# Issuing half of the cached value pages from SyncE instead of GpSimd during the chunk chain

### What does this kernel compute?

```python
def fox_sample(q, k, v, logf, past_k, past_v, past_logf):
    ...
    p = jax.nn.softmax(jnp.concatenate([s_past, s_new], axis=-1), axis=-1)
    o = (jnp.einsum('bhqk,bkhd->bqhd', p[..., :p_len].astype(past_v.dtype), past_v)
         + jnp.einsum('bhqk,bkhd->bqhd', p[..., p_len:].astype(v.dtype), v))
...
past_v = cache_v[l][page_table].reshape(n_seq, n_pages * PAGE_SIZE, B_HEADS, B_HEAD_DIM)
```

```python
    def step(s, inp):
        r_t, d_t, k_t, v_t, kk_t, a_t = inp
        sa = jnp.einsum('bhij,bhj->bhi', s, kk_t)
        s = (s * d_t[:, :, None, :] - sa[..., None] * (kk_t * a_t)[:, :, None, :]
             + v_t[..., None] * k_t[:, :, None, :])
        return s, jnp.einsum('bhij,bhj->bhi', s, r_t)
```

### What was edited?

The first eight turns stay with POOL. From turn 8 on, POOL issues only buffers 0 to 3 of each turn, and SP buffers 4 to 7, in groups of turns placed between its other loads. SP's pages count on one semaphore, and TensorE waits for all four of a turn before the first. Everything else stays.

```diff
+SP_PAGES = 8
...
+        value_in = sem("value_in")
...
+            ids = buf("ids_row")[0:1, :].bitcast(I32)
+            value_rows = cache_v.rearrange("l n s h d -> (l n) s (h d)")
+
+            def value_pages(first, last):
+
+                for r in range(first, last):
+                    four = [sp.value_load(ids[:, RING * r + 4 + i:RING * r + 5 + i], min_val=0, max_val=POOL - 1) for i in range(4)]
+                    for j, page in enumerate(four, 4):
+                        sp.wait_ge(page_free[j], NS * PAGES // RING + r + 1)
+                        load(pages[:, j, :], value_rows[ds(page, 1), :, :].rearrange("o p d -> (o p) d"), value_in)
+
             sp.wait_ge(phase_end, 3 * (PRE + 1))
+            value_pages(SP_PAGES, SP_PAGES + 2)
             late_weights("u0B0", "u0B1")
...
                 gate_rows_of(0, q)
+            value_pages(SP_PAGES + 2, SP_PAGES + 8)
             sp.wait_ge(wkv_ready, 1)
             store(new_wkv_sample.rearrange("l b h (e i) j -> (l b h e) (i j)", e=2), buf("wkv"))
+            value_pages(SP_PAGES + 8, SP_PAGES + 10)
             sp.wait_ge(wkv_ready, 2)
...
             sp.wait_ge(krows_out, NT * 16)
+            value_pages(SP_PAGES + 10, SP_PAGES + 13)
             full(sp, "st3")
             for u in range(4):
                 halves = wov[:, :, 256 * u:256 * (u + 1)].rearrange("p (c a) n -> p c a n", c=NC)
                 for a in range(2):
                     load(first_wo(u)[:, :, a, :], halves[:, :, a, :], first_wo_in)
+            turn = SP_PAGES + 13
             for q in range(3, 16):
+                last = min(NS * PAGES // RING, SP_PAGES + 13 + 3 * ((5 + 2 * q) // 3) // 4)
+                value_pages(turn, last)
+                turn = max(turn, last)
                 read(sp, up_job(0, q - 3))
                 gate_rows_of(0, q)
...
+            value_pages(turn, NS * PAGES // RING)
             late_weights("wq0_1")
...
-            for past, cache in enumerate((cache_k, cache_v)):
+            turns = NS * PAGES // RING
+            for cache, count, done, ahead in ((cache_k, turns, 0, RING), (cache_v, SP_PAGES, turns, RING),
+                                              (cache_v, turns - SP_PAGES, turns + SP_PAGES, 4)):
...
+                with pool.Fori(0, count) as g:
+                    for half in range(0, ahead, 4):
+                        four = [pool.value_load(ids[:, ds(g * RING + done % turns * RING + half + i, 1)], min_val=0, max_val=POOL - 1)
+                                for i in range(4)]
+                        for j, page in enumerate(four, half):
+
+                            pool.wait_ge(page_free[j], g + (1 + done))
+                            pool.dma_start(pages[:, j, :], rows_of[ds(page, 1), :, :].rearrange("o p d -> (o p) d"))\
+                                .then_inc(page_loaded[j], 16)
...
                     j = pg % RING
-                    pe.wait_ge(page_loaded[j], 16 * (32 + 4 * n + pg // RING + 1))
+                    turn = 4 * n + pg // RING
+                    if j < 4 or turn < SP_PAGES:
+                        pe.wait_ge(page_loaded[j], 16 * (32 + turn + 1))
+                    else:
+                        pe.wait_ge(value_in, 64 * (turn - SP_PAGES + 1))
                     mm(vo, scores[:, :, n * PAGES + pg], pages[:, j, :],
                        start=0 < pg < 4, stop=pg >= PAGES - 4).then_inc(page_free[j], 1)
```

### Where does the old version spend its time?

One profiled execution on the slowest core, in us unless ns is written; L12 is line 12 of the kernel. 1 busy time (PEld: TensorE's weight loads), 2 busy tenths in 40 slices (PEclk: granted clock), 3 DMA queues, 4 the chain that ended last, 5 costly groups with the idle time before them and its releaser, 6 DMA issues.

```text
span 2576.6 us, 32164 instructions
## 1 busy us (share of the span) xinstructions
PE 2049.6 (80%) x10414; PEld 852.9 (33%) x10414; DVE 1671.8 (65%) x3941; ACT 293.1 (11%) x645; POOL 1424.9 (55%) x1559
## 2 busy tenths in 40 slices
PE   4999999889889987678888678887766666767665
PEld 3444444534445667322233123332111111111111
DVE  3389998855543435866665786665877876657642
ACT  2112222322111111011000101000000000000000
POOL 0233332223333302767777776777776777777774
PEclk7999999989999988799999999999999999999898
DMA  7476776578577626999999999999999999999997
GB/s 271 129 262 227 256 259 213 191 261 295 181 232 238 227 84 229 345 382 398 402 385 367 373 375 340 397 398 355 378 352 352 348 357 354 370 352 380 351 364 272
DMA packets 264204, 792.53 MB, mean 308 GB/s; under 512 B 33272, under 2 KB 64732, under 8 KB 263544
## 3 DMA queue, kind: packets, MB, share of 16 engines
q0 software_dynamic: 191008, 680.63, 71.9%
q1 hardware_dynamic: 73056, 110.08, 12.4%
HBM read 779.50 MB, written 11.09 MB: 307 GB/s over the span
## 4 chain that ended last, share of the span: by engine, by line
POOL 38%; issue 14%; DMA 2%; DVE 2%; another core or an unknown queue 2%; PE 1%; PEld 0%; PEldq 0%; ACT 0%; POOLq 0%; DVEq 0%; ACTq 0%
POOL arena L967 38%; DMA arena<-in_peer_v,arena 2%; PE bank L1600 1%; DVE arena L2786 0%; PE bank L1574 0%; DMA arena<-in_peer_u,arena 0%; DVE arena L2738 0%; PEldq L1621 0%; DVE arena L2717 0%; DVE arena L2724 0%; DVE arena L2720 0%; DVE arena L2735 0%; PEld bank L1600 0%; ACT L1916 0%
## 5 line engine op out<-in xcount | busy, mean ns | idle before, releaser
L1600 PE MATMUL bank<-arena 128*32 128x512 f32 x2048 | 924.3, 629 | 354.7 <-DMA arena<-in_peer_v,arena 272.1
L2786 DVE CUSTOM_DVE_ANT_0 arena<-arena 128x1024 f32<-128x1024 f32 x512 | 624.5, 1222 | 359.9 <-DMA arena<-in_peer_u,arena 305.5
L967 POOL DMA_INDIRECT arena<-in_peer_u,arena x520 | 563.2, 1083 | 287.1 <-issue 152.0
L967 POOL DMA_INDIRECT arena<-in_peer_v,arena x520 | 584.7, 1124 | 218.4 <-issue 156.3
L1600 PEld LDWEIGHTS bank<-arena 128*32 128x32 f32 x2048 | 179.3, 112 | 1012.6 <-DMA arena<-in_peer_v,arena 527.1
L992 PE MATMUL bank<-arena 128*128 128x128 f32 (+8 forms) x1528 | 386.2, 407 | 16.1 <-issue 5.7
L950 POOL DMA_DIRECT2D arena<-in_cache_k x256 | 137.4, 537 | 347.4 <-issue 220.9
L1668 ACT ACTIVATE arena<-bank 128x512 f32<-128x512 f32 (+13 forms) x362 | 155.5, 430 | 1362.4 <-remote 285.9
L992 PEld LDWEIGHTS bank<-arena 128*128 128x128 f32 (+3 forms) x1528 | 237.6, 189 | 163.5 <-issue 146.8
L950 POOL DMA_DIRECT2D arena<-in_cache_v x256 | 137.3, 537 | 272.6 <-issue 165.3
L2077 DVE TENSOR_TENSOR arena<-arena 128x512 f32<-128x512 f32 x256 | 175.3, 685 | 65.3 <-ACT arena L1668 47.5
(11 more groups left out here) (299 smaller groups left out, 1635.2 us busy)
## 6 DMA issues: line engine op xcount, KB each, us to landing
arena<-in_cache_k POOLq DMA_DIRECT2D x256, 256.0 KB, 3.6
arena<-in_cache_v POOLq DMA_DIRECT2D x256, 256.0 KB, 4.4
arena<-in_w_ada SPq DMA_DIRECT2D x12, 2048.0 KB, 12.7
arena<-in_w_in SPq DMA_DIRECT2D x10, 2048.0 KB, 11.7
arena<-in_peer_wq SPq DMA_DIRECT2D x16, 1024.0 KB
arena<-in_peer_u,arena POOLq DMA_INDIRECT x520
arena<-in_peer_v,arena POOLq DMA_INDIRECT x520
scratch_gates<-arena SPq DMA_DIRECT2D x16, 256.0 KB, 2.8
```

The costliest lines, as they stand in the source:

```text
L967: nc.gpsimd.indirect_dma_start(gathered[:, j, :], None, tables[kind[0]][:, :], OFF(ap=index, axis=0)).then_inc(row_in[j], 16)
L1600: ins = mm(acc[u][32 * j:32 * (j + 1), :], spread[:, n % 2, b, :], gathered_row(("v", t, x))[:, 512 * u:512 * (u + 1)], start=x < 4, stop= ...
L2786: release(nc.vector.tensor_tensor_reduce(out=row, in0=row, in1=h2[:, t, :], scale=1.0, scalar=0.0, op0=MUL, op1=ADD, accum_out=gelu[:, at: ...
```

### How fast was the old version?

| what | before |
|---|---|
| median of 3 runs | 2587.96 us (2578.54 to 2594.95) |
| profiled execution, its own time | 2578.29 us |
| its span in the profile | 2576.6 us |
| PE / DVE / POOL busy over the span | 2049.6 / 1671.8 / 1424.9 us |
| value pages' loads, first and last start | 494.5 and 900.5 us |
| PE busy in 620 to 695 us | 65.80 of 75.00 us |
| PE busy in 695 to 770 us | 60.27 of 75.00 us |
| PE busy in 770 to 845 us | 70.15 of 75.00 us |
| PE busy in 845 to 915 us | 64.97 of 70.00 us |

### What happened to the run time?

Slower: a run takes 1.9% more time than it did.

The changed kernel took 2629.99 us (median of 10 runs, 2617.47 to 2639.96). The kernel before, run beside it, took 2581.73 us. The ratio is 1.0186 with a 95% interval of 1.016 to 1.0212: the change costs about 48 us, 1.6 to 2.1%. The profiled execution after has a span of 2628.6 us, 52.0 us more than the one before.

The account below looks back on a forecast made before the run. The prediction took TensorE to bound the chunk chain. A gain of 10 us less a 4 us delay, plus a few us from pages freed sooner, made about 9 us less: 2579 us, range 2556 to 2595.

Parts of the forecast that it names:

- TensorE sets the pace: In the chunk chain, about 620 to 915 us, TensorE was said to be busy for 261 of 290 to 295 us.
- POOL is near its limit but not over it: In the chunk chain POOL was said to work about 1.2 us per page, some 230 us of 295.
- the charge for SP's order: In the chunk chain, SP's pages queue behind its large loads and gate-product waits; charged as one delay, about 4 us.
- the case of many late turns: SP, held by gate products, issues the last 11 turns one landing late: 48 us less 10, 2626 us; slowdown over 1%: 0.07.
- The wait behind the eight loads of 512 KB: On SP's in-order queue, value pages were said to wait behind eight loads that take 9.6 us to land.
- one count for four pages makes the first wait for the fourth: At TensorE's value products, SP's shared count delays a turn's first page until its fourth; no separate size given.
- The gain of up to 10.3 us from TensorE's wait for pages: In the chunk chain, TensorE's 13 waits for pages, 10.3 us, were the most plainly there to win.

### Why was the prediction wrong?

The main cause: SyncE (SP) runs one program in order, and the change puts value pages behind its waits for VectorE's gate products and for the sample states. So eight times the loads of four pages went out 8 to 16 us after their buffers were free, and TensorE wanted the pages before they had landed. Its waits for value pages in the chunk chain rose from 10.3 to 63.2 us, 54.2 us of it in these eight waits of 3.6 to 10.6 us, and the kernel went from 2581.73 to 2629.99 us. With the pages kept on SP and only placed earlier in its program the time was that of the kernel before (ratio 1.0002, 0.9975 to 1.0028).

- The prediction said that TensorE sets the pace and that POOL is near its limit but not over it. That held. POOL lost half of its loads and then waited 277.1 us for TensorE; in the kernel with the pages placed earlier it waited 226.5 us, and the time was no better than before. In no kernel that was run did taking page issues off POOL win anything. The Trainium skill, "Perfetto Trace Analysis", section "DMA Optimizations", says that balancing may help if descriptor generation is the bottleneck; that condition was not met here, for POOL was not the bottleneck: before the change, too, it waited 48.8 us for TensorE to free pages.
- The step that failed is the charge for SP's order: one delay of about 4 us. There were eight, 54.2 us together. Six of them, 41.1 us, stood behind gate products; two, 13.2 us, behind the sample states. The trace of the kernel before had what was needed to weigh it: SP waits there 78.5 us in 8 pieces and 23.3 us in 5 for the two instructions that mix gate products, and 98.7 us once for the sample states. Set against the diff, which places pages right behind those very waits, that makes lateness the likely case.
- The prediction named the case of many late turns, 11 turns of one landing (4.4 us) each, which gave 2626 us, but put only 0.07 on any slowdown over 1%. The mechanism of that case is the one that came. That its time lies so near the measured 2629.99 us is in part luck: six of those 11 turns were late, not all, by 6.8 us on average and not 4.4, and two further delays came from the sample states, which it did not name.
- The wait behind the eight loads of 512 KB, which the prediction feared first, did not come: the pages behind them were issued from 787.57 us on, and TensorE's products of them, at 794.29 us, began without a wait for a page.
- One late turn costs more than a page's landing. In the changed kernel 2.7 us pass after a gate row's issue until the first page is issued, mostly for reading four page numbers (809.27 to 811.99 us); then SP takes 1.9 to 2.8 us to issue four pages, and TensorE has the last of them some 4 to 6 us later (5.5 us in that example, 814.80 to 820.32 us). With the page numbers read ahead the first piece fell to 0.5 us and the kernel took 2603.51 us, ratio 1.0115 to the kernel before. The Trainium skill, "DMA: Bandwidth & Descriptors", section "Anatomy of one DMA — SWDGE (gpsimd) path", says that DMA engines do not wait on semaphores and that such a wait takes place on the sequencer that issues the DMA, before dispatch. The section is on GpSimd's path; SP's waits and its late issues here agree with it.
- The longest wait, 10.6 us, is made of the same pieces: TensorE was idle for 3.4 us before SP began to issue (834.87 to 838.28 us), for 2.1 us while it issued, and for 5.1 us until the pages were there. A weight load of 1 MB stood 2.8 us ahead of these pages on SP's queue; a delay by it does not show, since the last piece took 5.5 us in the wait that ended at 820.32 us, with no such load ahead. A kernel without that load was not tried.
- That one count for four pages makes the first wait for the fourth was feared too. It was not tried alone, but it can't be the main cause: the kernel with the pages placed earlier keeps the count and lost nothing.
- The gain of up to 10.3 us from TensorE's wait for pages did not come. In the kernel with the pages placed earlier 21.9 us of such waits were left between 620 and 920 us, 14.3 us of them in three waits for SP's pages; what a placement without these would win was not tried. Why that kernel is as fast as the one before, with twice the waits, was not taken apart by a run. In the profile the value products themselves are busy for 72.6 us there and for 90.6 before: four pages that are all there take 1.06 us together in the timeline, where a page that comes alone takes 1.03 us.

### What carries over to other kernels?

Before work is moved to another engine's queue, list that engine's own waits in the trace before, with their lengths, and hold them against the place of the moved instructions in its program: waits that cost nothing so far become the delay of everything behind them. Ask first how long the engine that sets the pace waits for the busy one; here it was 10.3 us of 295, and relieving POOL won nothing. If loads must share an engine that issues in order, put each at the first place where its buffer is free, and do its preparation (here reading the page numbers) ahead of the wait.

### What did the runs show of the hardware?

Behind a long wait TensorE's granted clock is lower for some time, so the work there takes longer too. The changed kernel by stretch; the columns are the stretch, its length, busy time of PE, PEld, DVE, ACT and POOL, then the granted clock, the DMA share and GB/s:

```profile
809.00:814.80 5.80, 5.80 (x107) 4.23 (x102) 2.30 (x4) 1.01 (x2) 2.14 (x4) 1.00 0.45 151
814.80:820.30 5.50, 0.03 (x2) 0.00 (x0) 3.05 (x6) 0.00 (x0) 0.00 (x0) 0.78 0.78 275
820.30:824.50 4.20, 3.83 (x41) 1.98 (x41) 0.00 (x0) 0.00 (x0) 0.00 (x0) 0.50 0.00 0
```

TensorE was busy throughout at a granted clock of 1.00, then had almost no work for 5.5 us; for the next 4.2 us the granted clock was 0.50, the lower of its two levels (1.2 GHz), and the products of four pages took 1.91 us where they take 1.06 to 1.07 us at full clock. Over the chain the granted clock was 0.83 after (620 to 966 us) and 0.96 before (620 to 910 us). What the lower clock adds to the 48 us was not measured by a run; TensorE's busy time over the chain did not rise, since the value products took less (75.6 us after, 90.6 before).
